# Four of VectorE's 19 convolution taps formed on GpSimd, in an accumulator of its own, in a two-block transformer kernel

### Which function is being tuned?

```python
D_MODEL = 1024; SEQ = 256; CONV_WIDTH_2 = 31

def conformer_conv(x, w_pw1, b_pw1, w_dw, b_dw, g, b, w_pw2, b_pw2):
    h = x @ w_pw1 + b_pw1
    a, gate = jnp.split(h, 2, axis=-1)
    h = a * jax.nn.sigmoid(gate)
    h = lax.conv_general_dilated(
        h, w_dw[:, None, :].astype(h.dtype), window_strides=(1,),
        padding=[(CONV_WIDTH_2 - 1, 0)],
        dimension_numbers=("NWC", "WIO", "NWC"),
        feature_group_count=D_MODEL) + b_dw
    h = jax.nn.silu(layer_norm(h, g, b))
    return h @ w_pw2 + b_pw2

def second_block(...):
    ...
    mix = conformer_conv(...)                      # layer 0
    x = layer_norm(ALPHA * x + mix, ...)
    x = layer_norm(ALPHA * x + grouped_moe(...), ...)
    ...
```

### What does the change do?

GpSimd forms taps 12 to 15 of each tile in `nrm`, as a multiply into a scratch tile and an add into the accumulator (the first tap takes the bias and writes the accumulator at once). VectorE begins at tap 16, waits for GpSimd's pair, and adds the accumulator in one instruction over both tiles, ahead of the addition of TensorE's bank.

```diff
+POOL_TAPS = 4
...
             pool.dma_start(slot_no, t_slots).then_inc(two_loaded, 16)
+            done = 0
+            for j in range(1, 8, 2):
+                evacuated(pool, U0["pw1"] + j - 1)
+                evacuated(pool, U0["pw1"] + j)
+                for i in range(PE_TAPS, PE_TAPS + POOL_TAPS):
+                    for k in (j - 1, j):
+                        src, weight = glu[:, k, i:i + T], V("w_dw", i * 8 + k)
+                        if done > 1:
+                            pool.wait_ge(pool_step, done - 1)
+                        if i == PE_TAPS:
+                            ins = nc.gpsimd.tensor_scalar(nrm[:, k, :], src, weight, V("b_dw", k),
+                                                          ALU.mult, ALU.add)
+                        else:
+                            ins = nc.gpsimd.tensor_scalar(cen[:, 2 + k % 2, :], src, weight, None, ALU.mult)
+                        ins.then_inc(pool_step, 1)
+                        done += 1
+                    if i == PE_TAPS:
+                        continue
+                    for k in (j - 1, j):
+                        pool.wait_ge(pool_step, done - 1)
+                        nc.gpsimd.tensor_tensor(nrm[:, k, :], nrm[:, k, :], cen[:, 2 + k % 2, :], ALU.add)                            .then_inc(pool_step, 1)
+                        done += 1
+                pool.wait_ge(pool_step, done)
+                pool.sem_inc(pool_taps, 1)
...
                 for k in (j - 1, j):
                     step[0] += 1
-                    vx.tensor_scalar(pre[:, k, :], glu[:, k, PE_TAPS:PE_TAPS + T],
-                                     V("w_dw", PE_TAPS * 8 + k), V("b_dw", k), ALU.mult, ALU.add).then_inc(dve_step, 1)
-                for i in range(PE_TAPS + 1, TAPS):
+                    tap = PE_TAPS + POOL_TAPS
+                    vx.tensor_scalar(pre[:, k, :], glu[:, k, tap:tap + T],
+                                     V("w_dw", tap * 8 + k), None, ALU.mult).then_inc(dve_step, 1)
+                for i in range(PE_TAPS + POOL_TAPS + 1, TAPS):
...
                 ve.wait_ge(dve_step, step[0])
+                ve.wait_ge(pool_taps, j // 2 + 1)
+                own(vx.tensor_tensor(pre[:, j - 1:j + 1, :], pre[:, j - 1:j + 1, :],
+                                     nrm[:, j - 1:j + 1, :], ALU.add))
                 ve.wait_ge(diag_used, (j + 1) * PE_TAPS)
```

More of the change, by code:

```diff
@@ L378, in build @@
         diag_used = sem("diag_used")
+        pool_step = sem("pool_step")
+        pool_taps = sem("pool_taps")
         ah_ready = sem("ah_ready")
```

### Where does the old version spend its time?

How to read it: one execution, slowest core, us unless ns; L and a number is a source line. 1 busy time by engine, 2 the same in 40 slices (tenths; PEclk the granted TensorE clock), 3 DMA queues, 4 the chain that set the end, 5 groups by cost and what they waited for, 6 DMA issues and landing times.

```text
span 2266.5 us, 40286 instructions
## 1 busy us (share of the span) xinstructions
PE 2160.7 (95%) x14694; PEld 1985.4 (88%) x14694; DVE 1601.6 (71%) x2315; ACT 1303.5 (58%) x1986; POOL 17.9 (1%) x38
## 2 busy tenths in 40 slices
PE   7999998999999999999999898999998989999996
PEld 7999977999999999999999797788887878788885
DVE  4665465689977886555555695699996654799994
ACT  4334444444567775444444554588885663587873
POOL 1000000000000000000000000000000000000000
PEclk8999999999999999999999999899999998899998
DMA  5444514555544445555555331299996431599992
GB/s 197 164 163 168 176 38 149 177 177 181 180 159 140 140 133 169 181 185 181 181 184 181 114 112 38 99 370 369 364 362 253 131 112 38 185 369 368 366 364 91
DMA packets 119078, 436.92 MB, mean 193 GB/s; under 512 B 13418, under 2 KB 13461, under 8 KB 118320
## 3 DMA queue, kind: packets, MB, share of 16 engines
q1 hardware_dynamic: 117072, 426.82, 53.6%
q0 software_dynamic: 1888, 8.49, 1.2%
HBM read 431.59 MB, written 3.67 MB: 192 GB/s over the span
## 4 chain that ended last, share of the span: by engine, by line
PE 87%; DVE 8%; ACT 3%; issue 1%; DMA 1%; POOL 0%; DVEq 0%; SPq 0%; ACTq 0%; POOLq 0%
PE bank L713 25%; PE bank L714 25%; PE bank L715 25%; PE bank L912 3%; DVE pre_t L2088 2%; PE bank L755 2%; PE bank L1093 1%; DVE wl L515 1%; PE bank L853 1%; PE bank L829 1%; PE bank L1005 1%; DMA rbias<-in_rbias 0%; PE bank L1122 0%; PE bank L1165 0%; ACT wh L509 0%
## 5 line engine op out<-in xcount | busy, mean ns | idle before, releaser
L509 ACT ACTIVATE wh<-ring 128x1024 fp32r<-128x1024 f32 x812 | 856.3, 1059 | 585.1 <-PE bank L715 558.1
L713 PE MATMUL bank<-xh,wh 128*128 128x256 f32 x3232 | 929.6, 288 | 26.9 <-DVE xl L555 18.5
L714 PE MATMUL bank<-xl,wh 128*128 128x256 f32 x3232 | 918.2, 284 | 0.0
L715 PE MATMUL bank<-xh,lows 128*128 128x256 f32 x2848 | 808.7, 284 | 0.0
L515 DVE TENSOR_TENSOR lows<-ring,wh 128x1024 fp32r<-128x1024 f32 x372 | 454.2, 1224 | 333.7 <-ACT wh L509 332.5
L713 PEld LDWEIGHTS bank<-xh,wh 128*128 128x128 f32 x3232 | 624.0, 193 | 35.1 <-issue 26.9
L714 PEld LDWEIGHTS bank<-xl,wh 128*128 128x128 f32 x3232 | 624.2, 193 | 2.5 <-issue 2.4
L515 DVE TENSOR_TENSOR wl<-ring,wh 128x1024 fp32r<-128x1024 f32 x440 | 529.5, 1223 | 97.3 <-ACT wh L509 91.9
L715 PEld LDWEIGHTS bank<-xh,lows 128*128 128x128 f32 x2848 | 549.4, 193 | 0.0
L713 PE MATMUL bank<-wh,xh 128*128 128x512 f32 (+1 forms) x672 | 253.9, 378 | 9.7 <-issue 6.1
L715 PE MATMUL bank<-wh,xl 128*128 128x512 f32 (+1 forms) x672 | 249.3, 371 | 0.0
(11 more groups left out here) (295 smaller groups left out, 2084.8 us busy)
## 6 DMA issues: line engine op xcount, KB each, us to landing
ring<-in_weights SPq DMA_DIRECT2D x812, 512.0 KB, 4.4
bias_rows<-big POOLq DMA_DIRECT2D x1, 1536.0 KB, 6.3
h<-in_x POOLq DMA_DIRECT2D x1, 1024.0 KB, 8.2
big<-in_keys POOLq DMA_DIRECT2D x1, 1024.0 KB, 6.6
kept_h<-h POOLq DMA_DIRECT2D x1, 1024.0 KB, 10.4
h<-kept_h POOLq DMA_DIRECT2D x1, 1024.0 KB, 5.0
att_t<-bias_rows POOLq DMA_DIRECT2D x8, 128.0 KB, 2.3
out<-h SPq DMA_DIRECT2D x1, 1024.0 KB, 3.9
```

What stands on the lines that cost most here:

```text
L509: nc.scalar.activation(hi, ring[:, x % RING, :], ACT.Copy).then_inc(hi_ready, 1)
L713: nc.tensor.matmul(out, w[0], x[0], start=start, stop=False, **kw)
L714: nc.tensor.matmul(out, w[0], x[1], start=False, stop=False, **kw)
L715: return nc.tensor.matmul(out, w[1], x[0], start=False, stop=stop, **kw)
```

### What were the times without the change?

| what | value |
|---|---|
| median of three runs | 2266.93 us |
| profiled execution, its own time | 2268.28 us |
| its span | 2266.5 us |
| TensorE busy, whole span | 2160.7 us (95%) |
| VectorE busy, whole span | 1601.6 us (71%) |
| ScalarE busy, whole span | 1303.5 us (58%) |
| GpSimd busy, whole span | 17.9 us (1%), 38 instructions |
| taps on VectorE (L2088), first and last start | 1289.0 and 1366.4 us |
| 1310 to 1325 us: busy TensorE, VectorE, ScalarE, GpSimd | 15.00, 14.96, 7.03, 0.00 us |
| 1352 to 1367 us: the same | 12.92, 14.97, 5.86, 0.00 us |

### What was predicted before the run?

The prediction took VectorE and TensorE as both full, VectorE without slack. Exclusion of 5.9 us less 2.2 us relief made 3.7 us per pair, four times 14.8 us, so 2282 us, range 2261 to 2302.

### What happened to the run time?

About level: a run takes 0.4% more time than it did.

The kernel takes 2277.94 us (median of seven runs, 2273.02 to 2280.80) against 2267.26 us before (seven runs, 2263.85 to 2272.97). The ratio is 1.004, with a 95% interval of 1.0024 to 1.0056: slower by 0.4%, 5.4 to 12.7 us. The profiled execution took 2280.80 us, its span is 2279.0 us.

What follows compares the result with a forecast made beforehand.

Steps and rivals of the forecast that it cites:

- VectorE and TensorE were both full: Where the change acts: TensorE idles only 0.19 and 0.16 us behind VectorE until the last pair, where it waits 2.70 us.
- The relief: VectorE's taps, per pair: eight multiply-adds fewer (3.1 us), one wide addition (0.70 us) and 0.2 us draining more: 2.2 us less.
- The cost of exclusion: Per pair, GpSimd's eight multiplies at 0.33 us and six additions at 0.54 us, all holding up VectorE: 5.9 us.
- the forecast's own rule: VectorE's four pairs: each costs GpSimd's whole time less 2.2 us, the two engines excluding each other.
- the net loss: VectorE, each pair: 5.9 - 2.2 = 3.7 us more, counted four times for lack of slack: 14.8 us.
- GpSimd would be done before VectorE wanted its sum: Each pair: GpSimd's 5.9 us is less than VectorE's remaining taps, about 12 us.
- The other side: Engines run side by side; only the last pair's 2.2 us is won, about 2265 us; chance of within 0.5%: 0.43.

### Why was the prediction right, and which of its sizes were off?

The main cause of the slowdown is that GpSimd's arithmetic and VectorE's multiply-adds hold each other up when both read SBUF and VectorE reads two tensors from it. With GpSimd's work in place, 28 multiply-adds of a pair took 15.64 us. With it taken away and all else of the change kept, they took 11.17 us, the stage (first tap to last addition, 79.21 us before the change) fell from 86.79 to 76.22 us and the kernel from 2277.94 to 2265.84 us. With it in place but VectorE's second tensor read from PSUM, they took 11.04 us and the kernel 2265.95 us. Memsets on GpSimd for the same 13 us per pair, which read nothing, left them at 11.16 us; that kernel took 2271.33 us, 0.03 to 0.48% above the kernel before, and where it lost the time beyond its stage (77.72 us) is not known. The Trainium skill, page "SBUF — State Buffer", section "Who interferes with whom", states this rule: a VectorE instruction with two SBUF inputs contends with a GpSimd instruction that reads SBUF, not with one that only writes it. By that rule the multiply-adds of these three runs come out as they did.

Point by point:

- That VectorE and TensorE were both full, so that relief of VectorE could pay only in the last pair, held. With GpSimd idle the first three pairs took 63.07 us against 63.49 us before, and the last 13.15 us against 15.72 us.
- The relief was put at 2.2 us per pair (eight multiply-adds of 0.387 us less, one addition and 0.2 us of draining more). With GpSimd idle it measured 2.57 us in the last pair; the addition cost 0.72 us with its drain.
- The cost of exclusion was put at 5.9 us per pair, worked out from memsets that wrote at 0.81 ns a column. This term was mis-sized: it measured 4.4 to 4.5 us (17.61 against 13.15 us for the last pair), 0.32 us per GpSimd instruction on average: 0.47 us for an addition, 0.22 us for a multiply, 0.14 us for a multiply with the bias.
- That this term came so near was luck, as it holds two errors that nearly cancel. The fourteen instructions were put at 5.9 us; they take 11.0 us (44.2 us over four pairs, where VectorE had one SBUF input) and took 13.0 us in the change, a memset being no measure of arithmetic. And the two engines were taken to exclude each other for the whole of that time; VectorE lost 4.5 us to those 11.0 us. With GpSimd's true time the forecast's own rule would have given 4 x (11.0 - 2.2) = 35 us more, about 2302 us.
- That the net loss counts in each of the four pairs held, since VectorE's stream had no slack. But the net was 1.9 us (from pair to pair 23.06 against 21.16 us) and not 3.7 us, so the stage lost 7.6 us and not 14.8 us. The forecast of 2282 us was nevertheless only 4 us too high, as the medians differ by 10.7 us (interval 5.4 to 12.7 us): some 3 us came from outside the stage and were no term of the sum. That too is luck.
- That GpSimd would be done before VectorE wanted its sum held, by 3.08 us, though GpSimd took 13.0 us and not 5.9 us: VectorE's remaining taps took longer too.
- The other side was that the engines run side by side, at about 2265 us. That is what the kernel does once the shared read is gone: 2265.84 and 2265.95 us beside 2268.53 us for the kernel before, a gain too small to be told from none.

The profiled execution after is 12.5 us longer than the one before, and the two traces tell where. VectorE's first tap lies 0.6 us later, the stage adds 7.6 us, and the eight matmuls that form the averages behind it add 0.7 us. TensorE's granted clock was higher in the next 8 us (0.88 from 1387.6 us, against 0.57 from 1378.7 us before), and at VectorE's first residual addition the kernel after is 7.1 us behind (1396.62 against 1389.50 us). Another 2.6 us go in the first matmuls of the experts, where the granted clock fell. The kernel before, the kernel after, and the change with GpSimd idle, each behind 3 us in which TensorE stood idle (stretch, us, busy PE, PEld, DVE, ACT, POOL, granted clock, DMA share, GB/s):

```profile
1455.50:1461.50 6.00, 6.00 (x26) 4.87 (x27) 2.84 (x3) 3.19 (x3) 0.00 (x0) 1.00 0.34 113
1462.40:1468.40 6.00, 6.00 (x15) 4.73 (x16) 1.23 (x1) 1.51 (x2) 0.00 (x0) 0.53 0.25 83
1455.10:1461.10 6.00, 5.95 (x15) 4.78 (x16) 1.23 (x1) 1.45 (x2) 0.00 (x0) 0.54 0.26 87
```

The same loss stands in the trace with GpSimd idle, so it is not the price of the two engines holding each other up. Why the clock fell there and not in the trace before, and where the last 3 us go, stays open; so does how much of this the medians hold, with one trace of each kernel.

### What carries over to other kernels?

Before moving elementwise work from VectorE to GpSimd, look at what VectorE runs at the same time: if its instructions read two tensors from SBUF, each GpSimd instruction that reads SBUF costs VectorE time. Here it was 0.47 us for an addition and 0.22 us for a multiply of 256 columns, 0.69 us for a tap that needs both, against the 0.387 us that VectorE saves by giving the tap away. Beside multiply-adds with one SBUF input the same work cost VectorE nothing (11.04 us for 28). Price GpSimd's arithmetic from arithmetic and not from memsets, and check first whether the engine behind VectorE could use the time at all; here TensorE had 0.35 us of idle time to give in three of four pairs.

### What did the runs show of the hardware?

- The exclusion is partial. In 12 us of uninterrupted GpSimd arithmetic VectorE still ran about 20 two-input instructions, and one of them (1291.98 to 1292.68 us) began and ended within one GpSimd multiply (1291.85 to 1292.86 us, where the profile's spans on GpSimd are rough). GpSimd's instructions last 0.68 to 0.92 us where nothing holds them up, and cost VectorE less than that: an addition of 0.73 us costs it 0.47 us, a multiply of 0.92 us costs it 0.22 us, a multiply with the bias of 0.68 us costs it 0.14 us. GpSimd loses as well, 0.14 to 0.20 us for each instruction. The Trainium skill ("SBUF — State Buffer", section "SBUF: two separate sides") speaks of an exclusive lock for the whole instruction, with the other engine fully blocked; for these operations the measurement does not agree.
- VectorE's multiply by a pointer scalar, one SBUF input and 256 columns, was not held up by GpSimd's arithmetic (354 ns in the change), but was by its memsets: 1115 ns in the median, 0.76 us more, beside memsets of about 0.95 us. Why the one held it up and the other did not stays open. With the memsets its line reads (count, least, median and greatest ns, first and last start):

```profile
L2108 DVE TENSOR_SCALAR pre_t<-norm_t,vec x8: 1103/1115/1141, 1290.6 to 1354.7; 128x256 f32<-128x256 f32 x8
```

- A short wait of TensorE was followed by a lower clock. After its 2.32 us of idle time in the first pair of the change the granted clock was 0.50, the lower of its two levels (1.2 GHz), for the next 3 us, into which 15 matmuls fell, against 27 in the 3 us after them at 1.00 (stretch, us, busy PE, PEld, DVE, ACT, POOL, granted clock, DMA share, GB/s):

```profile
1305.00:1308.00 3.00, 0.68 (x6) 0.50 (x4) 2.93 (x5) 2.36 (x6) 0.00 (x0) 0.93 0.00 0
1308.00:1311.00 3.00, 3.00 (x15) 3.00 (x16) 3.00 (x4) 2.57 (x9) 0.00 (x0) 0.50 0.71 202
1311.00:1314.00 3.00, 3.00 (x27) 3.00 (x27) 2.89 (x7) 1.06 (x1) 1.91 (x3) 1.00 0.81 284
```
